# Raw rows transposed with their row factors applied behind the products, and convolution chunks set apart, in a three-layer transformer kernel

**Profiler page.** How to read it: one execution, slowest core, us unless ns; L and a number is a source line. 1 busy time by engine, 2 the same in 40 slices (tenths; PEclk the granted TensorE clock), 3 DMA queues, 4 the chain that set the end, 5 groups by cost and what they waited for, 6 DMA issues and landing times.

```text
span 2030.5 us, 35295 instructions
## 1 busy us (share of the span) xinstructions
PE 2002.8 (99%) x14178; PEld 1826.7 (90%) x14178; DVE 1392.0 (69%) x2079; ACT 1095.3 (54%) x1761; POOL 146.5 (7%) x150
## 2 busy tenths in 40 slices
PE   8999999999999999999999999999999999999998
PEld 6889899899988889998999989998888989899996
DVE  7866688745556777678775556556578677886555
ACT  6677466534443667658544443433468756753442
POOL 1200000000000001720000000000000380000000
PEclk9999999999999999999999999999999999999999
DMA  7434456545754444553645754575344554464563
GB/s 276 161 126 145 156 187 211 203 137 187 254 174 147 166 144 142 187 171 125 228 134 187 249 176 146 186 254 185 131 166 142 161 184 155 146 208 146 186 208 123
DMA packets 273003, 355.23 MB, mean 175 GB/s; under 512 B 10203, under 2 KB 226029, under 8 KB 272877
## 3 DMA queue, kind: packets, MB, share of 16 engines
q1 hardware_dynamic: 271533, 349.23, 51.2%
q0 software_dynamic: 1344, 4.23, 0.8%
HBM read 352.35 MB, written 1.08 MB: 174 GB/s over the span
## 4 chain that ended last, share of the span: by engine, by line
PE 89%; DVE 6%; ACT 3%; issue 2%; POOL 1%; DMA 0%; DVEq 0%; ACTq 0%; POOLq 0%
PE ps L798 24%; PE ps L800 17%; PE ps L807 17%; PE ps L808 7%; PE ps L802 7%; PE ps L792 4%; PE ps L794 4%; PE ps L793 4%; DVE ring_r L1881 2%; PE ps L1277 1%; PE ps L1023 1%; POOL small L2630 1%; ACT ring_hi L1400 1%; PE ps L1208 1%; DVE conv_s L2376 1%
## 5 line engine op out<-in xcount | busy, mean ns | idle before, releaser
L1881 DVE TENSOR_TENSOR ring_r<-ring,ring_hi 128x1024 fp32r<-128x1024 f32 x602 | 732.6, 1224 | 417.7 <-ACT ring_hi L1400 416.4
L1400 ACT ACTIVATE ring_hi<-ring 128x1024 fp32r<-128x1024 f32 x602 | 632.6, 1059 | 595.1 <-PE ps L807 364.6
L798 PE MATMUL ps<-xT_hi,ring_hi 128*128 128x256 f32 x2784 | 682.2, 284 | 1.7 <-issue 1.7
L800 PE MATMUL ps<-xT_r,ring_hi 128*128 128x256 f32 x2784 | 672.5, 280 | 0.0
L798 PEld LDWEIGHTS ps<-xT_hi,ring_hi 128*128 128x128 f32 x2784 | 524.7, 188 | 16.8 <-issue 12.1
L800 PEld LDWEIGHTS ps<-xT_r,ring_hi 128*128 128x128 f32 x2784 | 524.8, 189 | 0.0
L807 PE MATMUL ps<-xT_hi,ring_r 128*128 128x256 f32 x2784 | 384.9, 280 | 0.0
L807 PEld LDWEIGHTS ps<-xT_hi,ring_r 128*128 128x128 f32 x2784 | 353.1, 188 | 0.0
L2630 POOL TENSOR_TENSOR small<-small,const 128x1 f32<-128x1 f32 (+3 forms) x32 | 38.0, 1187 | 1841.5 <-DVE small L2305 1268.5
L802 PE MATMUL ps<-ring_hi,tok_r 128*128 128x512 f32 x344 | 135.7, 395 | 0.0
L798 PE MATMUL ps<-ring_hi,xT_hi 128*128 128x512 f32 x312 | 125.4, 402 | 2.6 <-issue 2.6
(11 more groups left out here) (374 smaller groups left out, 2881.8 us busy)
## 6 DMA issues: line engine op xcount, KB each, us to landing
ring<-in_w_mix_in SPq DMA_DIRECT2D x88, 1024.0 KB, 5.0
ring<-in_ffn_w_in SPq DMA_DIRECT2D x80, 1024.0 KB, 5.0
ring<-in_ffn_w_out SPq DMA_DIRECT2D x44, 1024.0 KB, 4.8
ring<-in_w_branch SPq DMA_DIRECT2D x24, 1024.0 KB, 5.1
ring<-in_w_in SPq DMA_DIRECT2D x22, 1024.0 KB, 5.0
ring<-in_w_ffn_up SPq DMA_DIRECT2D x22, 1024.0 KB, 5.0
ring<-in_w_ffn_down SPq DMA_DIRECT2D x11, 1024.0 KB, 4.9
ring<-in_w_mix_out SPq DMA_DIRECT2D x8, 1024.0 KB, 5.9
```

Source lines behind the costliest of these rows:

```text
L798: pe.matmul(out_, stat[0], mov[0], start=first, stop=False)
L800: pe.matmul(out_, stat[0], mov[1], start=False, stop=False)
L1400: act.activation(half_of(high_of(s), s, q), half_of(ring[:, s % SLOTS, :], s, q), ACT.Copy).then_inc(w_hi, 1)
L1881: return dve.tensor_tensor(lo, whole, hi.bitcast(F32), ALU.subtract)
```

**Old kernel.**

- median of three runs: 2034.75 us
- profiled execution, time / span: 2032.28 / 2030.5 us
- granted TensorE clock (mean): 0.998
- TensorE matmuls busy: 2002.8 us (99%)
- VectorE / ScalarE / GpSimd busy: 1392.0 / 1095.3 / 146.5 us (69 / 54 / 7%)
- chain that ended last, by engine: PE 89%, DVE 6%, ACT 3%, issue 2%, POOL 1%
- weight split, high half (ScalarE L1400), mean of one: 1059 ns
- weight split, low half (VectorE L1881), mean of one: 1224 ns
- PE / DVE busy in 10 us from 70 and from 80 us: 9.56, 8.29 / 9.75, 8.13 us
- PE busy in 50 us from 650, 700 and 750 us: 49.61, 48.73, 49.31 us

**Reference program.**

```python
def rmsnorm(x, g):
    y = x * lax.rsqrt(jnp.mean(x * x, axis=-1, keepdims=True) + EPS)
    return y * g
# first block
h = rmsnorm(x, mix_norm_g[l])                 # 256 x 1024
proj = h @ w_in[l]
qa, ka, va, qd, kd, vd, qm, graw = jnp.split(proj, split_at, axis=-1)
...                                           # q, k normalised per head, turned by position
gates = jax.nn.sigmoid(graw).reshape(B, S, N_BRANCHES, D_MODEL)
mem_n = rmsnorm(mem, mem_norm_g[l])           # 256 x 1024
mkv = mem_n @ w_mem_kv[l]
...
merged = gates[:, :, 0] * o_a + gates[:, :, 1] * o_d + gates[:, :, 2] * o_m
# the mixer of the two later layers
qa, ka, va, zb, xbc, dtb, qc, kc, vc, gpre = jnp.split(h @ w_in, SPLIT_POINTS, axis=-1)
...                                           # xbc: depthwise convolution of width 4, then silu
```

**Patch.** In the first block x and the memory are transposed as loaded; their gain is applied as they leave PSUM, as before for x, and their row factor (the inverse root of the mean square) where the products are drained: as ScalarE's scale in the chunks with tokens on the partitions, and, in the gate chunks, by a VectorE multiplication with the factors spread over all partitions by a matmul of ones with a diagonal. Both row tiles of x are copied, scaled and split before the first slot is split. The second tile of x is loaded before the first slot, which comes as two halves, each with its semaphore. The filler matmuls are gone. In the first chunk the order of products within a quarter is all high parts, then the low ones, and the quarters go (tile 0, half 0), (1, 0), (0, 1), (1, 1). In the mixers the chunks go qa, ka, xbc, qa, ka, xbc.

```diff
-    jobs = [(a, "qa", n, 2) for n in range(2)] + [(a, "ka", n, 2) for n in range(2)] + [(b, "xbc", n) for n in range(2)]
+    jobs = [job for n in range(2) for job in ((a, "qa", n, 2), (a, "ka", n, 2), (b, "xbc", n))]
...
-    for name, c, h in (("dt_split", 2, 0), ("dt_rows", 3, 1), ("dt", 4, 0)):
+    for name, c, h in (("dt_split", 2, 0), ("dt_rows", 4, 0), ("dt", 5, 0)):
...   # SyncE
-            sp.dma_start(rows[0:KD, 0, :], ins["mix_norm_g"][0:1].rearrange("l (a b) -> (l a) b", b=P)).then_inc(g1_loaded, 16)
+            for i, name in enumerate(("mix_norm_g", "mem_norm_g")):
+                sp.dma_start(rows[i * KD:(i + 1) * KD, 0, :], ins[name][0:1].rearrange("l (a b) -> (l a) b", b=P)).then_inc(gains_loaded, 16)
...
-            load(None, *min((c.slots[0], c.srcs[0]) for c in head1[:1]))
             load_x(1)
+            for q in range(HALVES):
+                a = ins["w_in"][0][q * 2 * P:(q + 1) * 2 * P, 0:BANK].rearrange("(k p) n -> p k n", p=P)
+                d = ring[:, 0, :].rearrange("p (k n) -> p k n", n=BANK)[:, 2 * q:2 * q + 2, :]
+                sp.dma_start(d, a).then_inc(w_loaded[0] if q else half_loaded, 16)
             load(None, head1[0].slots[1], head1[0].srcs[1])
...
-            sp.dma_start(mem_g, ins["mem_norm_g"][0:1, :].to_broadcast([P, D])).then_inc(mem_loaded, 16)
...   # TensorE
+            def first_tile(c, h, t):
+                s = c.slots[h]
+                w = block(s, BANK)
+                stats = [[a[:, 4 * h + k, t * P:(t + 1) * P] for a in acts[c.act]] for k in range(4)]
+                movs = [[v[:, k, :] for v in w] for k in range(4)]
+                wait_xT(c.event, t, h)
+                for k in range(4):
+                    if k % HALVES == 0:
+                        wait_block(None, s, k // HALVES, part=w_hi)
+                    high_products(bank(2 * c.pair + t), stats[k], movs[k], movs[k], h == 0 and k == 0)
+                for k in range(4):
+                    if k % HALVES == 0:
+                        wait_block(None, s, k // HALVES)
+                    mm = low_product(bank(2 * c.pair + t), stats[k], movs[k], movs[k], h == 1 and k == 3)
...
-                        one_tile(L, c, 0, 0)
-                        turn_tile(c.event, xhat, 1)
+                        first_tile(c, 0, 0)
                     elif q == 0:
-                        for t_, h_ in ((0, 1), (1, 0), (1, 1)):
-                            one_tile(L, c, h_, t_)
+                        for t_, h_ in ((1, 0), (0, 1), (1, 1)):
+                            first_tile(c, h_, t_)
...
+            def turn_raw(src, t):
+                for g in range(2):
+                    for k in range(4):
+                        tr = pe.transpose(ps[:, 4 + 2 * t + g, k * P:(k + 1) * P], src[:, t, (4 * g + k) * P:(4 * g + k + 1) * P], ident)
+                    tr.then_inc(hat_turned, 1)
+            def spread():
+                pe.wait_ge(diag_ready, 1)
+                pe.wait_ge(in_loaded, 16)
+                pe.matmul(bank(S0)[:, 0:TOK], ones, root_diag, start=True, stop=True).then_inc(spread_ready, 1)
             pe.wait_ge(first_loaded, 16)
-            pe.wait_ge(g1_loaded, 16)
-            pe.transpose(bank(2)[:, 0:KD], rows[0:KD, 0, :], ident[0:KD, 0:KD]).then_inc(gain_turned, 1)
-            turn_tile(0, xhat, 0)
-            warm(3, 7)
+            pe.wait_ge(x_loaded[0], 16)
+            turn_raw(x, 0)
+            pe.wait_ge(gains_loaded, 2 * 16)
+            pe.transpose(bank(2)[:, 0:2 * KD], rows[0:2 * KD, 0, :], ident[0:2 * KD, 0:2 * KD]).then_inc(gain_turned, 1)
+            pe.wait_ge(x_loaded[1], 16)
+            turn_raw(x, 1)
...
-                    norm(1, gb)
+                    pe.wait_ge(mem_loaded, 2 * 16)
+                    for t in range(T):
+                        turn_raw(gb, t)
...   # ScalarE
             for t in range(T):
                 act.wait_ge(x_loaded[t], 16)
-                square(x, 0, t)
                 if t == 0:
-                    first_highs(t)
-                split(None, t)
-            first_highs(1)
+                    square(x, 0, t)
+                raw_highs(0, t, xT_hi)          # eight scaled copies of 128 x 128, as first_highs
+            split(None, 0)
+            square(x, 0, 1)
+            split(None, 1)
...
             def memory():
-                norm_highs(1, acts["memT"][0])  # four copies of 128 x 512
+                for t in range(T):
+                    raw_highs(1, t, acts["memT"][0])
...   # drain of a chunk with tokens on the partitions
-                    act.activation(tok1[:, t, col:col + BANK], bank(2 * c.pair + t), ACT.Copy).then_inc(drained[2 * c.pair + t], 1)
+                    act.activation(tok1[:, t, col:col + BANK], bank(2 * c.pair + t), ACT.Copy, scale=row_root(t, int(c.act == "memT")))\
+                        .then_inc(drained[2 * c.pair + t], 1)
...   # VectorE
-            first_rows(0)                       # asks for the root, scales x into xhat
             dve.wait_ge(gain_turned, 1)
-            link(dve.tensor_copy(cols[:, 200:200 + KD], bank(2)[:, 0:KD]))
+            link(dve.tensor_copy(cols[:, 200:200 + 2 * KD], bank(2)[:, 0:2 * KD]))
             sync()
             dve.sem_inc(gain_ready, 1)
-            first_lows(0)
-            split(None, 0)
-            first_rows(1)
-            split(None, 1)
-            first_lows(1)
+            for t in range(T):
+                raw_lows(0, t, xT_hi, xT_lo)    # eight pieces of 128 x 128, as first_lows
+            for t in range(T):
+                split(None, t)
+            first_roots()                       # asks for the roots, writes the diagonal
...
             def memory_rows():
-                dve.wait_ge(mem_loaded, 3 * 16)
+                dve.wait_ge(mem_loaded, 2 * 16)
                 for t in range(T):
-                    rms_tile(gb, gb, mem_g, 1, t)
+                    r = row_root(t, 1)
+                    dve.wait_ge(sq_ready, 2 + t + 1)
+                    mem_asked[0] = ask(dve.tensor_scalar(r, r, 1.0 / D, RMS_EPS, ALU.mult, ALU.add))
             def memory():
+                dve.wait_ge(root_done, mem_asked[0])
+                dve.sem_inc(mem_root, 1)
                 for t in range(T):
-                    norm_lows(1, t, *acts["memT"])
+                    raw_lows(1, t, *acts["memT"])
...   # gate chunks: VectorE first, then ScalarE's Exp, Ln, Exp in place
+            def spread_gate(c, j):
+                if j == 0:
+                    wait_products(dve, None, c)
+                k, b = 4 * c.index + 2 * j, 2 * c.pair + j
+                dve.tensor_tensor(wide[:, k:k + 2, :], tiles(b), spread_root.unsqueeze(1).to_broadcast([P, 2, TOK]), ALU.mult)\
+                    .then_inc(drained[b], 1)
```

More of the change, by code:

```diff
@@ L321, in program @@
     steps1 += [step for beat in rest1 for step in beat]
-    for step, chunk, part in (("angles", 0, 1), ("sines", 0, 3), ("rotations", 1, 1), ("conv_rows", 2, 1), ("memory_rows", 3, 1), ("memory", 4, 1)):
+    for step, chunk, part in (("angles", 0, 1), ("sines", 0, 3), ("rotations", 1, 1), ("conv_rows", 2, 1), ("memory_rows", 3, 1), ("memory", 4, 1), ("spread", 6, 0)):
         steps1.insert(steps1.index(("half", head1[chunk], part // HALVES, part % HALVES)) - 1, (step,))
@@ L378, in program @@
         const1 = xbc[:, KD:KD + 3, :].rearrange("p a n -> p (a n)")
-        mix_g, mem_g = (kT[:, 4 * i:4 * i + 4, :].rearrange("p a n -> p (a n)") for i in range(2))
-        ffn_g = mix_g
+        ffn_g = kT[:, 0:4, :].rearrange("p a n -> p (a n)")
         gains1 = qcT[:, 4:6, :].rearrange("p a n -> p (a n)")[:, 0:6 * HD]
@@ L464, in program @@
         pos_loaded = sem("pos_loaded")
+        gains_loaded, half_loaded, mem_root = sem("gains_loaded"), sem("half_loaded"), sem("mem_root")
+        diag_ready, spread_ready, spread_copied = sem("diag_ready"), sem("spread_ready"), sem("spread_copied")
         cum_ready, cum_copied, row_stored, cum_turned, cum_done = (sem(n) for n in ("cum_ready", "cum_copied", "row_stored", "cum_turned", "cum_done"))
@@ L696, in branch1_banks, with row_root, raw_gain @@
             return ((0, 1, S0), (S1, TB, OB))[j % 2]
-        def first_gain(k):
-            return cols[:, 200 + k:201 + k]
+        spread_root, root_diag = conv_s[:, 0, 0:TOK], conv_s[:, 1, 0:TOK]
+        def row_root(t, event=0):
+            return small[:, 64 + 2 * event + t:65 + 2 * event + t]
+        def raw_gain(event, k):
+            return cols[:, 200 + KD * event + k:201 + KD * event + k]
         def bank(b):
@@ L867, in staged_rows @@
                             mm.then_inc(stage_used, 1)
+            def first_tile(c, h, t):
[12 more added lines that the diff above has]
+                    mm = low_product(bank(2 * c.pair + t), stats[k], movs[k], movs[k], h == 1 and k == 3)
+                    if t == T - 1 and k % 2:
+                        used(mm, k // 2)
             def half(L, c, h, q):
@@ L1064, in score1 @@
                     pe.wait_ge(masked1, u)
```

(110 more changed lines are left out.)

**Predicted.** TensorE was taken to bound the kernel (2002.8 of 2030.5 us busy), so only its idle time could pay. Start -0.8, memory -1.1, spread product +0.4, chunks -0.6 sum to -2.1 us: 2032.6 us, range 2029.6 to 2035.2.

**Outcome.** Change in run time: -0.24%.

| | before | after |
|---|---|---|
| median, runs | 2033.51 us, 7 (2031.91 to 2035.18) | 2027.88 us, 7 (2026.11 to 2030.83) |
| profiled execution, time / span | 2032.28 / 2030.5 us | 2030.83 / 2029.0 us |
| TensorE / VectorE / ScalarE busy | 2002.8 / 1392.0 / 1095.3 us | 2003.8 / 1397.8 / 1097.4 us |
| granted TensorE clock (mean) | 0.998 | 0.998 |

Ratio after to before 0.9976, 95% interval 0.9966 to 0.9987: faster by 5.6 us. The spans of the two profiled executions differ by only 1.5 us. The profiled execution of before lies under the median of its runs, that of after is the longest of its seven; so each place is read in the traces first, and the sum is then held against medians.

The account below looks back on a forecast made before the run.

Parts of the forecast that it names:

- no change as the likeliest case: Whole kernel: time within 0.2% of before, chance 0.66; faster by over 0.2% had 0.26, slower by over 0.2% 0.08.
- Convolution chunks apart: Mixers: TensorE loses some 1.3 us between 700 and 750 us, mostly in attention turns; estimated gain 0.3 us a layer.
- Memory: Before TensorE's 2.2 us wait near 81 us: VectorE about 1.1 us ahead, the wait shrinking by as much.
- The start: Up to the first product: still near 12.9 us, then transposes gone (-1.03), a short wait added (+0.2): about -0.8 us.
- its rival: Without fillers, slow first products cost 2 us; reordered chunks add a 0.5 us wait a layer: about 2036 us; no separate chance.
- Gates hidden under the products: First block's gates: scaling, twelve passes with VectorE 70% busy, hides under the products; the spread product adds about 0.4 us.

**Why the forecast of a small gain fell short.**

The forecast was 2.1 us of gain with no change as the likeliest case; measured were 5.6 us (2033.51 to 2027.88 us, ratio 0.9966 to 0.9987 of before).

The main cause is idle time of TensorE taken out in two places, and neither is the raw transposes at the start. With the mixers' convolution chunks apart, one wait for the convolution's banks goes in each mixer, 0.89 and 0.94 us in the traces; that edit alone took the kernel from 2034.06 to 2032.16 us, and undoing it in the changed kernel gave 2030.28 us for 2027.88. With the memory's rows no longer scaled by VectorE, TensorE's wait for the last normalised rows near 81 us falls from 2.15 to 0.35 us; undoing that part in the changed kernel gave 2029.61 us. Held against the kernel before as it ran beside each (2034.06 us), the changed kernel without the one is still 3.8 us ahead and without the other 4.5, of 5.6. By the medians the two are thus worth some 1.8 to 2.4 and 1.2 to 1.7 us. These differences are not clear of the noise, as the intervals of the three ratios to the kernel before overlap; the sizes rest on the traces.

For the memory the traces give more than one size. In the first two profiles only 0.65 us of the shorter wait is VectorE's doing (rows at 81.06 us for 81.71); the other 1.15 us is TensorE arriving later (80.71 us for 79.56). With a start at full pace it is more: two kernels with filler matmuls at the start differ, up to the mixers, only in the memory's normalisation. With the change the wait near 81 us ends at 78.47 us and the first block's normalisation comes at 224.40; without it, at 80.73 and 228.20. That is 3.80 us, of which 2.26 us are the wait and 1.54 us half pace behind it. Where the rest of the 5.6 us lies is not settled (below).

Term by term:

- *Convolution chunks apart, forecast 0.3 us a layer.* Of the terms that fell short this is the most mis-sized: 0.9 us a layer, three times the forecast. In ten profiles a mixer took, from its layer norm to its root, 187.99 to 188.08 us with the chunks apart and 188.91 to 188.95 us with them side by side. The forecast put TensorE's loss between 700 and 750 us down to attention. It was a wait of 0.93 us at 702.26 us that ends right behind a VectorE convolution (699.49 + 2.68 us); the profile's list names it only "issue", which is no engine, and looking up which instruction ended just ahead would have priced it.
- *Memory, forecast 1.1 us from VectorE's balance* (1.0 by the forecast's own passes). The place was right, the size not. The passes came out near the forecast: the sixteen small subtractions cost 4.14 us against 4.3, and the four scalings, about 2.8 us in all, left VectorE's queue. What the forecast left out are the two waits of 0.67 us for GpSimd's root ahead of the scalings, which left with them, and that a late TensorE hides part of the relief: 0.65 us of it shows in the changed kernel's profile, 2.26 us with a start at full pace.
- *The wait's second price, not in the forecast.* A second profile of the kernel before, equal to the first until 81.77 us, was 1.5 us later at the first block's normalisation, because TensorE ran at a granted clock of 0.50 (1.2 GHz) for some 3 us behind that wait. Of five profiles with a wait of 2.15 us or more there, two show this; of five with 1.04 us or less, none. By the Trainium skill ("TensorE: Matmul & The Clock Gate", section "What's actually happening") the engine's clock is gated down or released by how busy it has lately been. The two traces with the drop agree; three with the same wait show no drop.
- *The start, forecast -0.8 us.* In the profiled run it was +1.15: TensorE reaches the wait near 81 us at 80.71 us in place of 79.56. The forecast named this as its rival: without filler matmuls TensorE idled 2.59 us ahead of the first product and ran the first products at half pace, 0.42 us apart. (The other half of that rival, a new wait of 0.5 us a layer from the reordered chunks, did not come.) With seven fillers back they stand 0.235 us apart, TensorE reaches the wait 1.44 us earlier than before the change, and the whole block ends 2.6 us earlier in the trace (224.40 us for 226.98). But the time's median hardly moves, 2027.66 for 2027.88 us. So in the timed runs as a rule the price seems not to be paid. That is inferred: three kernels without fillers had first profiled runs 1.7 to 3.2 us above their medians and a fourth 0.0, four with fillers -1.2 to +0.1. Second profiles lay 2.3 us above without fillers and 0.9 with, and part of such an excess stands elsewhere: from the first block's normalisation to the next layer norm the profile with the excess of 3.2 us took 385.49 us, with a recorded half-clock stretch, that of the kernel with seven fillers 382.75 without one. Both profiles of the changed kernel show the half pace at the start, and no unprofiled run can be looked into.
- *Gates hidden under the products, +0.4 us for the spread factors.* The spread matmuls took 0.43 us as forecast. The gates were not hidden: the last chunk's multiplication stands in series with ScalarE's passes, VectorE's next step comes 0.50 us later although TensorE was 0.38 us early, and from 81 us to the block's normalisation the change loses 1.15 us. Every profile without half pace in that stretch agrees: 144.77 us in two with the old gates, 145.90 to 145.95 in six with the changed ones.

In the two first profiles the terms add up: +1.15 - 1.80 + 1.15 - 0.89 - 0.94, and -0.2 in between where both have a half-clock stretch of nearly the same length, is -1.5 us, the difference of the spans. That this lies near the forecast of -2.1 is luck: the start and the gates cost 2.7 us more than forecast, while the memory and the chunks gave 1.9 us more. From there to the 5.6 us of the medians the start's half pace (2.6 us in the traces) and the half-clock stretches behind the wait (1.5 us in two profiles of five) are large enough; that they make it up is not shown. What the new start is worth by itself stays open as well: alone it measured 2031.62 us against 2033.81, alone with fillers 2032.38 against 2032.16, and in both traces TensorE waits near 81 us as long as before. With the fillers that wait ended 0.98 us earlier, but the gates took back 1.15 us behind it.

**What to carry to other kernels.**

A wait that a profile lists without a releaser still has one: look which instruction of any engine ended within 0.1 us ahead of it, and price the edit by that. A wait that shrinks is not yet a gain: look at both its ends, as here 1.15 of the 1.80 us were TensorE coming later. A wait of TensorE can cost more than itself, since half-clock work may follow it, and filler matmuls that look useless may be what keeps the next products at full pace. And an early start only pays as far as the stages behind it keep it; here the gates' new multiplication cost 1.15 us where the start with fillers had won 0.98.

**What the runs showed of the hardware.**

- A wait of TensorE of 2.16 us was followed by about 3 us at a granted clock of 0.50, in two of five profiles with such a wait.
- The clock's record can miss a stretch: in the changed kernel's profile the granted clock reads 1.00 from 12.4 to 17.6 us while products stand 0.42 us apart, against 0.235 at full pace; in the kernel with the memory put back the same spacing has 0.50 in the record. The spacing of equal matmuls is the safer reading.
- The unchanged kernel's median was 2034.06 us on one chip and 2032.16 on another: 1.9 us, a third of what was measured here. Single runs on either spread over 7 to 8 us, so that the chip makes the difference is not shown.
